# Where the gates' conditioning products run: out of the state-space scan, into the two normalisations

## The chip, the cores and the metric

One core of one Trainium2 chip runs the whole kernel. The metric is the device time of one execution in microseconds, taken as the median of several executions. Times inside the kernel come from one profiled execution and are counted from the start of its span.

## The reference, cut to what matters

One inference step of a one-layer decoder on a prompt of 512 tokens and 8 single-token samples, width 2048, all in fp32. A conditioning vector for the prompt and one for each sample (9 rows) give, by one product with `w_ada` (2048 x 12288, 96 MB), six vectors of 2048 for each row: shift, scale and gate for the attention half and for the expert half.

```python
def adaln(c, w_ada, b_ada):
    m = jax.nn.silu(c) @ w_ada + b_ada
    return jnp.split(m, 6, axis=-1)

    shift1, scale1, gate1, shift2, scale2, gate2 = adaln(c, w_ada, b_ada)
    h = modulate(rms_norm(x, norm1_g), shift1, scale1)
    q, k, v, q_idx, k_idx, w_idx, u = input_projection(h, w_in, q_gain, k_gain)
    a = attend(q, k, v, q_idx, k_idx, w_idx)
    s, h_re, h_im = s5_mixer(u, h0_re, h0_im, *ssm_params)
    mix = jnp.concatenate([rms_norm(a, attn_out_g), rms_norm(s, ssm_out_g)], axis=-1) @ w_out
    x = x + gate1[:, None, :] * mix
    h2 = modulate(rms_norm(x, norm2_g), shift2, scale2)
    x = x + gate2[:, None, :] * peer_ffn(h2, *peer_params)
```

`modulate(h, shift, scale)` is `h * (1 + scale) + shift`. The product is the same in both kernels; only when and in what pieces its columns are computed differs.

## The kernel before

The kernel is a sequence of stages. Each stage opens a block in which every engine (SP for transfers, TensorE, VectorE, ScalarE, GpSimd) has its own list of instructions, run in order; engines meet by semaphores, and no engine enters the next stage before all have left the last. Inside a stage SP issues transfers in order, and a `wait_ge` on SP holds back every transfer that is listed behind it.

**The conditioning product.** The class `Conditioning` (L212 on) computes `count` groups of W = 2048 columns of `w_ada`; group 0 is shift1, 1 scale1, 2 gate1, 3 shift2, 4 scale2, 5 gate2. A group has KD = 16 steps over the contracted dimension. A piece of weights holds KP = 2 steps (2 MB), and there are `nbuf` buffers for pieces. `load` (L237) issues all pieces on SP, each after `w_used` says that its buffer is free. `multiply` (L253) does given steps on TensorE: it waits for the piece and issues four matmuls of 32 columns of the array by 512 (L265; the profile shows each fp32 matmul as two rows, so 8 rows a step), and at a group's last step the bias (L273). `store` (L277) copies the sum on ScalarE (L282) and stores it in four parts (L287) to `m_rows` in memory, which later stages read.
The six groups are computed in three places:
- groups 0 and 1 alone in their own stage (`ada1`), before all else that needs them
- groups 2 and 3 beside the sample's selection (`ada4`, built in `beside`), with three buffers
- groups 4 and 5 in the scan of the state-space part (`ada2`, handed over as `guest`), with two buffers

**The normalisation**, `norm_modulate` (L316), runs twice: `norm1` before the input projection, `norm2` before the experts. SP loads shift, scale and gain, broadcast over 128 partitions (three transfers of 1 MB and two of 64 KB), and then the rows of x in five tiles (four of 128 tokens, one of 8) into two buffers; the load of tile t waits from t = 2 on for `x_used` to reach t - 1, which is set when VectorE has scaled tile t - 2. For each tile VectorE sums the squares (L385, L386), ScalarE takes the square root (L402), and VectorE takes the reciprocal (L388), scales (L389) and adds the shift (L392), which sets `h_ready`. TensorE then transposes the tile in 16 parts, four for each quarter (L416), ScalarE copies each quarter from PSUM into `hT` (L405), and VectorE keeps the rounding rest (L371, in `rests`). VectorE does `rests(t - 1)` after the shift of tile t. ScalarE's list is for each tile: the square root, then the four copies. So the square root of tile t + 1 stands behind the copies of tile t. In `norm2` GpSimd also stores each tile's rows (L360).

**The scan**, `ssm_scan` (L1522), has ST = 32 steps. GpSimd makes two tables of rotations for a step (L1568 to L1570, three operations each) up to three steps ahead. TensorE projects the input (L1590, one step ahead), adds the real and imaginary parts of the rotated input (L1600, L1601, called `sums`) and projects the state (L1581, called `outputs`). VectorE rotates the input (L1638, four operations, one step ahead), runs the recurrence (L1649, two), rotates back (L1655, four), takes the last column (L1657), and every fourth step adds the skip term (L1624). TensorE's order in step j is: inputs of j + 1, the guest's step j, sums of j, outputs of j - 1:

```python
            for j in range(ST):
                if j + 1 < ST:
                    inputs(j + 1)
                ada.multiply(pe, j * STEPS, STEPS)
                sums(j)
                if j >= 1:
                    outputs(j - 1)
```

With two groups the guest has 32 steps, one for each step of the scan (`STEPS` is 1).

Of the kernel before, what the change touches and what calls it, by code (L numbers as in the profile page):

```python
# [21 lines left out]
D = 2048  # L22
# [189 lines left out]
class Conditioning:  # L212
# [5 lines left out]
    KP = 2  # L218

    def __init__(self, nc, ctx, a, name, g0, g1, nbuf, cT, m_rows, ones):  # L220
        self.nc, self.cT, self.m_rows, self.ones = nc, cT, m_rows, ones
        self.g0, self.count, self.nbuf = g0, g1 - g0, nbuf
        st = Stage(nc, ctx, name)
        self.w = [st.sb(f"w{b}", [P, self.KP, self.W]) for b in range(nbuf)]
        self.bias = [st.sb(f"bias{b}", [P, self.CH]) for b in range(2)]
        self.row = [st.sb(f"row{b}", [P, self.CH]) for b in range(2)]
        self.ps = [st.ps(f"ps_m{b}", [P, 512]) for b in range(2)]
        self.w_loaded = [st.sem(f"w_loaded{b}") for b in range(nbuf)]
        self.bias_loaded = [st.sem(f"bias_loaded{b}") for b in range(2)]
        self.w_used = st.sem("w_used")  # L230
        self.summed = st.sem("summed")
        self.row_ready = st.sem("row_ready")
        self.row_stored = [st.sem(f"row_stored{b}") for b in range(2)]
        self.w_ada = a["w_ada"].rearrange("(k p) n -> p k n", p=P)
        self.b_ada = a["b_ada"].rearrange("(q n) -> q n", n=self.CH)

    def load(self, sp):  # L237

        per = KD // self.KP
        for piece in range(per * self.count):  # L240
# [75 lines left out]
def norm_modulate(nc, name, x_rows, gain, m_rows, shift_at, scale_at, hT, h_rows, ident):  # L316
# [4 lines left out]
    with ExitStack() as ctx:  # L321
# [18 lines left out]
        h_stored = st.dma_sem("h_stored")  # L340
        block = ctx.enter_context(nc.Block())

        @block.sync
        def _(sp):
# [5 lines left out]
            for t, (t0, n) in enumerate(TILES):  # L350
                if t >= 2:
                    sp.wait_ge(x_used, t - 1)
                sp.dma_start(x[t % 2][0:n, :], x_rows(t0, n)).then_inc(x_loaded[t % 2], 16)

# [44 lines left out]
        def _(act):  # L399
            for t, (t0, n) in enumerate(TILES):  # L400
                act.wait_ge(var_ready, t + 1)
                nc.scalar.activation(ss[0:n, 2:3], ss[0:n, 1:2], ACT.Sqrt).then_inc(std_ready, 1)  # L402
                for q in range(4):
                    act.wait_ge(h_turned, 4 * t + q + 1)
                    nc.scalar.copy(hT[:, 0, 4 * q:4 * q + 4, t0:t0 + n],  # L405
                                   ps[:, q, 0:4 * n].rearrange("p (k n) -> p k n", k=4)).then_inc(hT_copied, 1)

        @block.tensor
        def _(pe):
            for t, (t0, n) in enumerate(TILES):  # L410
                pe.wait_ge(h_ready, t + 1)
# [1110 lines left out]
def ssm_scan(nc, kept, hlast, ident, guest):  # L1522

    uT, sT, mag, low, high, bbT, cT = (kept[x] for x in ("uT", "sT", "mag", "low", "high", "bbT", "cT"))
    with ExitStack() as ctx:
# [24 lines left out]
        ada = guest(ctx)  # L1550
        STEPS = -(-KD * ada.count // ST)
        block = ctx.enter_context(nc.Block())

        @block.sync
        def _(sp):
            ada.load(sp)
# [17 lines left out]
        def _(pe):  # L1574
# [31 lines left out]
            for j in range(ST):  # L1606
                if j + 1 < ST:
                    inputs(j + 1)
                ada.multiply(pe, j * STEPS, STEPS)
# [54 lines left out]
        def _(act):  # L1664
            left = list(range(ada.count))
            for k in range(SW // P):
                while left and (left[0] + 1) * KD <= (4 * k + 5) * STEPS:
                    ada.store(act, left.pop(0))
                act.wait_ge(y_ready, k + 1)
                nc.scalar.activation(sT[:, k, 0:SEQ], y[:, :], ACT.Gelu_apprx_tanh).then_inc(s_ready, 1)  # L1670
            for c in left:
                ada.store(act, c)
            ada.stored(act)
# [1144 lines left out]
def build(nc, a, outs):  # L2818
# [23 lines left out]
    with ExitStack() as whole:  # L2842
# [7 lines left out]
        def modulation(ctx):  # L2850

            return Conditioning(nc, ctx, a, "ada2", 4, 6, 2, cT, m_rows, ones)

        with ExitStack() as ctx:
            hT = ctx.enter_context(nc.sbuf_tensor("hT", [P, 2, KD, NT], F32R))
            norm_modulate(nc, "norm1", x_rows, a["norm1_g"], m_rows, 0, D, hT, None, ident)
# [3 lines left out]
            with Together(nc) as both:  # L2860
                def beside():
                    project_rows(nc, "inp", hT, a["w_in"], proj, IN_COLS // 8, TILES[:NP_TILES], both, sets=1)

                    Conditioning.whole(nc, both, a, "ada4", 2, 4, 3, cT, m_rows, ones)
# [11 lines left out]
        with ExitStack() as ctx:  # L2876
            mixT = ctx.enter_context(nc.sbuf_tensor("mixT", [P, KD, NT], F32))
            with ExitStack() as inner:
# [5 lines left out]
                ssm_scan(nc, kept, hlast, ident, modulation)  # L2884
# [7 lines left out]
        with ExitStack() as ctx:  # L2892
# [3 lines left out]
            with ExitStack() as inner:  # L2896
                hT = inner.enter_context(nc.sbuf_tensor("h2T", [P, 2, KD, NT], F32R))
                norm_modulate(nc, "norm2", lambda t0, n: x2_rows[t0:t0 + n, :], a["norm2_g"], m_rows, 3 * D, 4 * D, hT, h2_rows, ident)
# [49 lines left out]
```

## Time and profile before

| | us |
|---|---|
| median of 3 runs | 4787.88 |
| lowest, highest | 4776.82, 4812.58 |
| the profiled execution's own time | 4789.62 |
| its span | 4787.8 |

The profile comes from one execution; instructions carry the line of the kernel that issued them. A row of the timeline has the start, the duration, the engine, the line, the operation with what it writes and reads, a count where equal instructions are merged, and in brackets how long the engine was idle before it and what ended that. A busy TensorE is not TensorE at its peak. The granted clock (PEclk) is the share of TensorE's full 2.4 GHz that it was allowed: 0.50 is 1.2 GHz. A row of busy time by stretch has the stretch, its length, then for TensorE (PE), its weight loads (PEld), VectorE (DVE), ScalarE (ACT) and GpSimd (POOL) the busy us and in brackets the number of instructions, then the granted clock, the mean busy share of the core's 16 DMA engines, and GB/s. Idle time of an engine that sets no end costs nothing.

### The profile page before, as it was taken

The page shows a single profiled execution, that of the slowest core. Times are in us where ns is not written, and L with a number is a line of the kernel's source. Part 1 is how long each engine was busy: PE and PEld are TensorE (multiplying, and loading weights), DVE is VectorE, ACT ScalarE, POOL GpSimd, SP SyncE. Part 2 cuts the span into 40 slices and gives each one's busy share as a digit, 9 for nine tenths or more (in the row PEclk, how much of TensorE's full clock was granted, in tenths as well). Part 3 has the DMA queues.
Part 4 walks back from the last instruction along what each step waited for, and adds up shares of the span by engine and source line. Part 5 has one row for each costly group of instructions (what it writes and reads, how often), then busy time and mean ns, then how long its engine had stood idle before and what let it go on. Part 6 is the DMA issues. An engine that isn't in the chain of part 4 may idle for free. (4 is left out here: it accounts for less than half of the span.)

```text
span 4787.8 us, 47160 instructions
## 1 busy us (share of the span) xinstructions
PE 3569.6 (75%) x14828; PEld 2354.0 (49%) x14828; DVE 3111.7 (65%) x4392; ACT 539.2 (11%) x963; POOL 1377.9 (29%) x1097
## 2 busy tenths in 40 slices
PE   4578994155399859849417886766799999999993
PEld 0257881132233357649416765322366666666660
DVE  0737999466687431159987887777766666566665
ACT  0432220122100121112101111000000000000000
POOL 0003440500166203223224342344332222222222
PEclk7778997557699879979758998888899999999996
DMA  8553445300222213242039999999999999899987
GB/s 328 175 166 93 118 151 237 93 9 9 70 103 106 76 44 112 100 147 71 18 155 381 422 422 389 409 394 401 402 397 377 376 376 379 342 375 378 372 326 283
DMA packets 304421, 1147.20 MB, mean 240 GB/s; under 512 B 43513, under 2 KB 116793, under 8 KB 202009
## 3 DMA queue, kind: packets, MB, share of 16 engines
q1 hardware_dynamic: 214170, 532.53, 30.6%
q0 software_dynamic: 81760, 572.78, 29.9%
q10 hardware_dynamic: 8368, 40.34, 2.2%
q8 instruction: 66, 1.08, 0.1%
q14 instruction: 57, 0.47, 0.0%
HBM read 1102.58 MB, written 47.17 MB: 240 GB/s over the span
## 5 line engine op out<-in xcount | busy, mean ns | idle before, releaser
L2562 PE MATMUL peer_ps_y<-peer_v,peer_w 128*128 128x512 f32 x2048 | 908.8, 605 | 223.4 <-DVE peer_w L2632 190.9
L2562 PEld LDWEIGHTS peer_ps_y<-peer_v,peer_w 128*128 128x128 f32 x2048 | 394.7, 194 | 728.2 <-issue 728.2
L2659 DVE SCALAR_TENSOR_TENSOR peer_acc<-peer_ring,peer_weight,peer_acc 128x2048 f32<-128x2048 f32 x256 | 601.4, 2349 | 95.2 <-DVE peer_acc L2642 64.1
L2575 PE MATMUL peer_ps_d<-dense_hT,peer_u 128*128 128x256 f32 x2688 | 583.6, 379 | 0.0
L2575 PEld LDWEIGHTS peer_ps_d<-dense_hT,peer_u 128*128 128x128 f32 x2688 | 510.7, 190 | 78.4 <-issue 10.1
L2383 PE MATMUL dgate_ps_h<-dense_hT,dgate_u 128*128 128x256 f32 x1408 | 332.9, 391 | 58.8 <-DMA dgate_u<-in_peer_u_tiles 58.7
L2542 POOL DMA_INDIRECT peer_ring<-in_peer_v,peer_place x256 | 321.3, 1255 | 125.8 <-POOL peer_place L2538 68.8
L488 PE MATMUL inp_ps<-inp_w,hT 128*128 128x458 f32 x1536 | 323.4, 372 | 23.5 <-POOL inp_w L469 17.6
L2657 DVE CUSTOM_DVE_ANT_0 peer_ring<-peer_ring,peer_h 128x2048 f32<-128x2048 f32 x128 | 293.4, 2292 | 60.0 <-DVE peer_acc L2642 33.8
L2357 DVE CUSTOM_DVE_ANT_0 dgate_ring<-dgate_ring,dgate_h 128x2048 f32<-128x2048 f32 x128 | 289.8, 2284 | 64.6 <-DMA dgate_ring<-in_peer_u,experts 64.4
L2642 DVE TENSOR_TENSOR peer_acc<-peer_acc,peer_ps_y 128x512 f32<-128x512 f32 x256 | 176.0, 688 | 229.7 <-PE peer_ps_y L2562 155.6
L2538 POOL COPY peer_place<-experts 128x3 int32 (+2 forms) x129 | 25.6, 198 | 1025.6 <-DVEq L2661 986.3
L2383 PEld LDWEIGHTS dgate_ps_h<-dense_hT,dgate_u 128*128 128x128 f32 x1408 | 268.8, 196 | 104.0 <-DMA dgate_u<-in_peer_u_tiles 69.1
L488 PEld LDWEIGHTS inp_ps<-inp_w,hT 128*128 128x128 f32 x1536 | 290.6, 190 | 56.1 <-issue 26.0
L2327 POOL DMA_INDIRECT dgate_ring<-in_peer_u,experts x128 | 200.3, 1565 | 267.2 <-DVE peer_dots L2357 247.5
L1987 PE MATMUL outp_ps<-outp_w,outp_mix 128*128 128x512 f32 (+1 forms) x960 | 225.2, 396 | 17.4 <-DVE outp_mix L2002 14.2
L2591 ACT ACTIVATE peer_hid<-peer_ps_d 128x256 f32<-128x256 f32 x84 | 32.3, 384 | 1633.6 <-PE peer_ps_d L2575 1633.6
L2542 POOL DMA_INDIRECT peer_ring<-in_peer_u,peer_place x128 | 196.6, 1536 | 60.8 <-POOL peer_place L2538 34.9
L1987 PEld LDWEIGHTS outp_ps<-outp_w,outp_mix 128*128 128x128 f32 (+1 forms) x960 | 161.9, 169 | 80.3 <-issue 19.0
L2112 PE MATMUL route_ps_q<-h2T,route_w 128*128 128x260 f32 x1536 | 187.9, 284 | 13.0 <-POOL route_w L2094 13.0
L2112 PEld LDWEIGHTS route_ps_q<-h2T,route_w 128*128 128x128 f32 x1536 | 186.3, 190 | 15.3 <-POOL route_w L2094 14.8
L469 POOL TENSOR_TENSOR inp_w<-inp_raw,inp_w 128x916 fp32r<-128x916 f32 x64 | 137.7, 2166 | 184.0 <-ACT inp_w L523 184.0
(381 smaller groups left out, 4513.6 us busy)
## 6 DMA issues: line engine op xcount, KB each, us to landing
peer_v<-in_peer_v SPq DMA_DIRECT2D x128, 1024.0 KB, 7.8
ada_w<-in_w_ada SPq DMA_DIRECT2D x48, 2048.0 KB, 14.5
peer_u<-in_peer_u_tiles SPq DMA_DIRECT2D x84, 1024.0 KB, 9.7
dgate_u<-in_peer_u_tiles SPq DMA_DIRECT2D x44, 1024.0 KB, 9.4
ins_raw<-in_w_in SPq DMA_DIRECT2D x64, 458.0 KB, 4.4
inp_raw<-in_w_in SPq DMA_DIRECT2D x64, 458.0 KB, 3.6
outp_raw<-in_w_out SPq DMA_DIRECT2D x32, 512.0 KB, 3.7
route_raw<-in_peer_w_q SPq DMA_DIRECT2D x32, 512.0 KB, 3.5
```

The lines of the kernel that those rows point to most:

```text
L488: last = nc.tensor.matmul(ps[0:n, e % sets, t, 0:CH], hT[:, x_part, k, t0:t0 + n], w[b][:, w_part, j, :], start=(k == 0 and part == 0), st ...
L1987: last = nc.tensor.matmul(ps[0:n, t, :], mix[:, x_part, k, t0:t0 + n], w[b][:, w_part, e, :], start=(k == 0 and part == 0), stop=(k == KD ...
L2112: last = nc.tensor.matmul(ps_q[n][e][:, 0:H], w[piece % NBUF][:, w_part, j, n * P:(n + 1) * P], hT[:, x_part, m * KP + j, e * H:(e + 1) * ...
L2327: pool.indirect_dma_start(ring[r][:, :], None, a["peer_u"], bass.IndirectOffsetOnAxis(ap=experts[:, 0, n:n + 1], axis=0)).then_inc(gathere ...
L2357: V.tensor_tensor_reduce(ring[r][:, :], ring[r][:, :], h[:, :], 1.0, 0.0, ALU.mult, ALU.add, dots[:, c:c + 1]).then_inc(used[r], 1)
L2383: ins = nc.tensor.matmul(ps_h[tile % 2][:, 0:DT], u[tile % NU][:, k, :], dense_hT[:, k, :], start=(k == 0), stop=(k == KD - 1))
L2542: pool.indirect_dma_start(ring[n % RING][:, :], None, table, bass.IndirectOffsetOnAxis(ap=place[:, half, n % HALF:n % HALF + 1], axis=0)). ...
L2562: last = nc.tensor.matmul(ps_y[q % 2 * DENSE + t][:, :], w[:, e, t * P:(t + 1) * P], v[q][:, e, :], start=(e == 0), stop=(e == FOUR - 1))
L2575: last = nc.tensor.matmul(ps_d[e % 2][:, 0:DT], u[e][:, k, :], hT[:, k, :], start=(k == 0), stop=(k == KD - 1))
L2642: own(V.tensor_tensor(region, region, ps_y[q % 2 * DENSE + t][:, :], ALU.add))
L2657: own(V.tensor_tensor_reduce(ring[r][:, :], ring[r][:, :], h[:, :], 1.0, 0.0, ALU.mult, ALU.add, dots_now[:, n:n + 1]))
L2659: own(V.scalar_tensor_tensor(out=acc[:, t, :], in0=ring[r][:, :], scalar=weight[:, t, bass.ds(i * SHARE + n, 1)], in1=acc[:, t, :], op0=AL ...
```

## The change

The guest leaves the scan. `norm_modulate` takes a guest of one group instead, with pieces of one step (KP = 1, 1 MB) and three buffers: group 2 in `norm1`, group 5 in `norm2`. The pair beside the sample's selection becomes groups 3 and 4.

In the normalisation SP issues the guest's pieces 0 to 2 ahead of its wait for the load of tile 2, 3 to 5 ahead of that for tile 3, 6 to 8 ahead of that for tile 4, and 9 to 15 after it. TensorE does four of the guest's 16 steps before it waits for the rows of each of tiles 0 to 3. ScalarE stores the guest's sum after all its copies and waits until it is stored.

```diff
-    KP = 2
-
-    def __init__(self, nc, ctx, a, name, g0, g1, nbuf, cT, m_rows, ones):
-        self.nc, self.cT, self.m_rows, self.ones = nc, cT, m_rows, ones
+
+    def __init__(self, nc, ctx, a, name, g0, g1, nbuf, cT, m_rows, ones, KP=2):
+        self.KP, self.nc, self.cT, self.m_rows, self.ones = KP, nc, cT, m_rows, ones
...
-    def load(self, sp):
+    def load(self, sp, first=0, pieces=None):
 
         per = KD // self.KP
-        for piece in range(per * self.count):
+        for piece in range(first, per * self.count if pieces is None else first + pieces):
...
-def norm_modulate(nc, name, x_rows, gain, m_rows, shift_at, scale_at, hT, h_rows, ident):
+def norm_modulate(nc, name, x_rows, gain, m_rows, shift_at, scale_at, hT, h_rows, ident, guest):
...
+        ada = guest(ctx)
+        SHARE = KD // NP_TILES
+        assert ada.count == 1 and ada.KP == 1
...
             for t, (t0, n) in enumerate(TILES):
                 if t >= 2:
+                    ada.load(sp, (t - 2) * ada.nbuf, ada.nbuf)
                     sp.wait_ge(x_used, t - 1)
                 sp.dma_start(x[t % 2][0:n, :], x_rows(t0, n)).then_inc(x_loaded[t % 2], 16)
+            done = (len(TILES) - 2) * ada.nbuf
+            ada.load(sp, done, KD - done)
...
+            ada.store(act, 0)
+            ada.stored(act)
 
         @block.tensor
         def _(pe):
             for t, (t0, n) in enumerate(TILES):
+                if t < NP_TILES:
+                    ada.multiply(pe, t * SHARE, SHARE)
                 pe.wait_ge(h_ready, t + 1)
...
-def ssm_scan(nc, kept, hlast, ident, guest):
+def ssm_scan(nc, kept, hlast, ident):
...
-        @block.sync
-        def _(sp):
-            ada.load(sp)
...
-                ada.multiply(pe, j * STEPS, STEPS)
                 sums(j)
...
-            left = list(range(ada.count))
             for k in range(SW // P):
-                while left and (left[0] + 1) * KD <= (4 * k + 5) * STEPS:
-                    ada.store(act, left.pop(0))
...
-            for c in left:
-                ada.store(act, c)
-            ada.stored(act)
...
-            norm_modulate(nc, "norm1", x_rows, a["norm1_g"], m_rows, 0, D, hT, None, ident)
+            norm_modulate(nc, "norm1", x_rows, a["norm1_g"], m_rows, 0, D, hT, None, ident,
+                          lambda c: Conditioning(nc, c, a, "ada3", 2, 3, 3, cT, m_rows, ones, 1))
...
-                    Conditioning.whole(nc, both, a, "ada4", 2, 4, 3, cT, m_rows, ones)
+                    Conditioning.whole(nc, both, a, "ada4", 3, 5, 3, cT, m_rows, ones)
...
-                ssm_scan(nc, kept, hlast, ident, modulation)
+                ssm_scan(nc, kept, hlast, ident)
...
-                norm_modulate(nc, "norm2", lambda t0, n: x2_rows[t0:t0 + n, :], a["norm2_g"], m_rows, 3 * D, 4 * D, hT, h2_rows, ident)
+                norm_modulate(nc, "norm2", lambda t0, n: x2_rows[t0:t0 + n, :], a["norm2_g"], m_rows, 3 * D, 4 * D, hT, h2_rows, ident,
+                              lambda c: Conditioning(nc, c, a, "ada6", 5, 6, 3, cT, m_rows, ones, 1))
```

## Rows read from the trace of the kernel before

**Rows 1.** The page, part 1: busy us (share of the span) xinstructions.

```profile
PE 3569.6 (75%) x14828; PEld 2354.0 (49%) x14828; DVE 3111.7 (65%) x4392; ACT 539.2 (11%) x963; POOL 1377.9 (29%) x1097
```

**Rows 2.** Busy time by stretch: first conditioning, first normalisation, scan, second normalisation.

```profile
9.70:96.00 86.30, 46.23 (x264) 8.32 (x264) 0.00 (x0) 0.59 (x1) 0.00 (x0) 0.83 0.94 390
102.00:170.40 68.40, 16.89 (x80) 15.10 (x80) 51.05 (x52) 12.01 (x26) 0.00 (x0) 0.50 0.30 111
1309.00:1612.00 303.00, 303.00 (x848) 91.89 (x847) 236.59 (x368) 5.00 (x8) 196.30 (x177) 1.00 0.26 98
...
2029.40:2097.40 68.00, 15.99 (x80) 14.81 (x80) 51.05 (x52) 10.84 (x25) 2.72 (x5) 0.60 0.47 174
```

**Rows 3.** Waits of VectorE, 1290 to 1632 us: total us, times, longest.

```profile
DVE scan_g L1649 <- PE scan_ps_f L1601: 58.6, 29, 3.8
```

**Rows 4.** Timeline of TensorE, one step of the scan: start us, us, engine, line.

```profile
1331.31 1.98 PE L1590 MATMUL scan_ps_u<-uT,ssm_bbT 32*128 32x512 f32 x4
1333.22 1.06 PE L265 MATMUL ada_ps_m<-ada_w,conditioning_T 128*32 128x512 f32 x8
1334.22 1.12 PE L1600 MATMUL scan_ps_f<-scan_m,ident 128*128 128x512 f32 x2
...
1341.40 1.12 PE L1590 MATMUL scan_ps_u<-uT,ssm_bbT 32*128 32x512 f32 x2
```

**Rows 5.** Timeline of VectorE in the scan, early and where it waits.

```profile
1331.21 3.72 DVE L1655 TENSOR_TENSOR scan_h<-scan_g,scan_turn 128x512 f32<-128x512 f32 x4
...
1340.56 3.73 DVE L1655 TENSOR_TENSOR scan_h<-scan_g,scan_turn 128x512 f32<-128x512 f32 x4
...
1470.08 2.33 DVE L1649 TENSOR_TENSOR_SCAN scan_g<-ssm_mag,scan_ps_f 128x512 f32<-128x512 f32 x2 [2.12 <-PE scan_ps_f L1601]
1472.55 2.50 DVE L1655 TENSOR_TENSOR scan_h<-scan_g,scan_turn 128x512 f32<-128x512 f32 x4
...
1475.54 0.75 DVE L1624 SCALAR_TENSOR_TENSOR scan_y<-uT,ssm_d,scan_ps_y 128x512 f32<-128x512 f32 x1 [0.22 <-DVE hlast L1657]
```

**Rows 6.** Timeline of GpSimd in the scan.

```profile
1340.95 1.59 POOL L1570 TENSOR_TENSOR scan_turn<-scan_tt 128x512 f32<-128x512 f32 x1
```

**Rows 7.** Timeline of the first conditioning stage.

```profile
9.72 0.40 SPq L246 DMA_DIRECT2D ada_w<-in_w_ada  x1
...
17.27 3.64 PE L265 MATMUL ada_ps_m<-ada_w,conditioning_T 128*32 128x512 f32 x16 [8.14 <-DMA ada_w<-in_w_ada]
...
73.49 3.53 PE L265 MATMUL ada_ps_m<-ada_w,conditioning_T 128*32 128x512 f32 x16 [3.04 <-DMA ada_w<-in_w_ada]
...
78.47 1.92 PE L265 MATMUL ada_ps_m<-ada_w,conditioning_T 128*32 128x512 f32 x16 [1.45 <-DMA ada_w<-in_w_ada]
```

**Rows 8.** Timeline of the first normalisation and the start of the next stage.

```profile
121.08 2.35 DVE L389 SCALAR_TENSOR_TENSOR norm_h<-norm_x,norm_ss,norm_amp_p 128x2048 f32<-128x2048 f32 x1
...
125.93 3.68 PE L416 MATMUL norm_ps<-ident,norm_h 128*128 128x128 f32 x16 [27.61 <-DVE norm_h L392]
...
130.56 2.35 DVE L389 SCALAR_TENSOR_TENSOR norm_h<-norm_x,norm_ss,norm_amp_p 128x2048 f32<-128x2048 f32 x1
...
140.83 2.35 DVE L389 SCALAR_TENSOR_TENSOR norm_h<-norm_x,norm_ss,norm_amp_p 128x2048 f32<-128x2048 f32 x1
...
156.75 3.65 PE L416 MATMUL norm_ps<-ident,norm_h 128*128 128x128 f32 x16 [6.62 <-DVE hT L371]
...
169.30 0.19 ACT L405 CAST hT<-norm_ps 128x32 fp32r<-128x32 f32 x1 [0.41 <-PE norm_ps L416]
...
170.38 107.80 SPq L460 DMA_DIRECT2D ins_raw<-in_w_in  x64
```

**Rows 9.** Timeline from the last copy of the conditioning stage to the normalisation.

```profile
98.38 0.59 ACT L282 COPY ada_row<-ada_ps_m 128x512 f32<-128x512 f32 x1 [41.21 <-PE ada_ps_m L273]
...
102.01 0.35 SPq L348 DMA_DIRECT2D norm_amp_p<-scratch_conditioning  x1
```

**Rows 10.** Timeline of GpSimd's queue in the second normalisation.

```profile
2053.98 0.59 POOL L360 DMA_DIRECT2D scratch_h<-norm_h  x1 [55.55 <-DVE norm_h L392]
```

More of the change, by code:

```diff
@@ L1549, in ssm_scan @@
         s_ready = st.sem("s_ready")
-        ada = guest(ctx)
-        STEPS = -(-KD * ada.count // ST)
         block = ctx.enter_context(nc.Block())
-        @block.sync
-        def _(sp):
-            ada.load(sp)
         @block.gpsimd
@@ L2848, in build @@
         Conditioning.whole(nc, None, a, "ada1", 0, 2, 4, cT, m_rows, ones)
-        def modulation(ctx):
-            return Conditioning(nc, ctx, a, "ada2", 4, 6, 2, cT, m_rows, ones)
         with ExitStack() as ctx:
             hT = ctx.enter_context(nc.sbuf_tensor("hT", [P, 2, KD, NT], F32R))
-            norm_modulate(nc, "norm1", x_rows, a["norm1_g"], m_rows, 0, D, hT, None, ident)
+            norm_modulate(nc, "norm1", x_rows, a["norm1_g"], m_rows, 0, D, hT, None, ident,
+                          lambda c: Conditioning(nc, c, a, "ada3", 2, 3, 3, cT, m_rows, ones, 1))
             project_rows(nc, "ins", hT, a["w_in"], proj, IN_COLS // 8, TILES[NP_TILES:])
```

## The prediction

> **What bounds the kernel now.** I read the page first, then the stretches, then the waits and the timeline of the stages that the diff touches. The page gives TensorE as the busiest engine over the whole, 75% of the span [rows 1]; that average says nothing of three short stages, so I went by stretches [rows 2]. The reader is to see there that the three stages touched differ in kind. The scan (1309 to 1612 us) has TensorE busy for all of its 303.00 us at the full clock, VectorE for 236.59, and a DMA share of 0.26: TensorE is the bound. The first and second normalisation (68.4 and 68.0 us) have TensorE busy for 16.89 and 15.99 us, VectorE for 51.05 in both, and a DMA share of 0.30 and 0.47: they look empty, but VectorE is three quarters busy, and the rest is a chain through other engines. The first conditioning stage runs at a DMA share of 0.94 and shows what a weight piece costs when transfers set the pace.
>
> In the scan VectorE waited 29 times for the sums of TensorE, 58.6 us in total [rows 3]. One step of TensorE is 10.09 us from L1590 to L1590, and the guest's product takes 1.00 us of it, from 1333.22 to 1334.22 [rows 4]. So the guest is wholly on the path there.
>
> **The scan: what is removed.** Without the product TensorE needs 10.09 - 1.00 = 9.09 us a step. VectorE is next. Where it waits for TensorE its step is 10.09 - 2.12 of waiting, about 8.1 us with the usual gap, and L1655 takes 2.50 us; early in the scan, where TensorE was not late, L1655 takes 3.73 and the step, from 1331.21 to 1340.56, is 9.35 us [rows 5]. The 1.2 us more fall where GpSimd is in its last operation of a table, at 1340.95 with 1.59 us [rows 6]; a wait of 2 us moves VectorE behind that operation, no wait puts it on top. Less work on TensorE takes the waits away, so the overlap comes back: the step becomes the larger of 9.09 and 9.35. That is 0.74 us less in 29 steps, 21.5 us. Seven steps also carry L1624, 0.75 us [rows 5], which TensorE's pace hides now; I take 0.4 of it as not hidden, since it also moves L1655 out of the overlap, 2.8 us in all. Gain: 19 us. Bounds: 16 us if all of L1624 shows (21.5 - 7 x 0.75); 31 us if the overlap stays away and TensorE keeps the pace (29 x 1.00, and 2 us for the two groups of 8 bias rows at the price of a step's 8). I take 19, because the early steps are the very regime that comes. The 32 MB of loads leave too; at a DMA share of 0.26 nobody waited for them, so 0.
>
> **The first normalisation: what is added.** Sixteen loads of 1 MB on SP's queue, 16 x 8 matmul rows on TensorE, 8 rows of bias, one copy and four stores on ScalarE. Two prices. A 2 MB piece from an idle queue took 17.27 - 9.72 = 7.55 us from issue to its first product, and in a full queue pieces followed each other by 4.98 us [rows 7]; so 2.5 us are fixed and 2.5 us is the price of a megabyte, 5.0 us for a lone 1 MB load. Sixteen rows took 3.53 us at the clock of 1.2 GHz and 1.92 at 2.4 [rows 7]; a step of 1 MB is half of that, 1.8 or 1.0 us. Granted was 0.50 in the first normalisation, 0.83 in the conditioning stage [rows 2].
>
> Then the order. TensorE does the guest's four steps before it waits for the tile's rows, and it runs in order, so the transposes stand behind the last of four loads. Behind the transposes stand ScalarE's four copies, behind these its square root for the next tile, and behind that VectorE's scaling: transposes at 125.93, scaling at 130.56 with 2.35 us [rows 8]. From the start of the transposes to the end of the next tile's scaling are 7.0 us, with nearly no slack. And at that end SP may issue the next row load and three pieces. So the loop closes: scaling done -> loads -> last product -> transposes -> scaling done.
> Tile 0: three pieces were queued early and land by 124.8 us, five row and broadcast megabytes after 102.01 being ahead of them (102.01 + 2.5 + 0.3 + 8 x 2.5). The scaling ends at 123.43 [rows 8]; then come the load of x and piece 3: two more megabytes in the full queue, landing at 130 to 131. With its product, the transposes start at 132.8 instead of 125.93: 6.9 us late, scaling of tile 1 done at 139.8.
> Tile 1 needs piece 7, third in a queue that has run dry: 2.5 + 3 x 2.5 = 10.0, the product 1.8, then 7.0: a round of 18.8 us, where it was 10.3 (130.56 to 140.83 [rows 8]). Tile 2 needs piece 11, again three megabytes behind the scaling (the sample rows are small): 18.8 and 0.3. Scaling done at 158.6, then 177.7.
> Tile 3: products 12 to 15 follow the transposes of tile 2, which end at 174.4; piece 15 can be issued when product 12 has freed its buffer, at 176.2, lands at 181.2, its product ends at 183.0, the bias rows at 184.9. The transposes were at 156.75 [rows 8]: 28 us late. The sample tile has no guest.
> After the last copy on ScalarE stand now its copy of the sum and the stores. In the conditioning stage, 98.38 to 102.01 are 3.6 us from such a copy to the next stage's first load [rows 9]; now 169.30 + 0.19 to 170.38 are 0.9 [rows 8]. That adds 2.8 us.
> Together 31 us at the slow clock. At the fast one five steps and the bias rows would save 0.8 to 0.9 each: 26 us. I take 29, nearer the slow end, as TensorE waits in each round. The Trainium skill (TensorE: Matmul & The Clock Gate, HAM oscillation) says that a short burst behind a DMA wait starts throttled again each round; this stage's 0.50 agrees, and by the rule alone the figure would be 31.
>
> **The second normalisation.** The same code with the same prices: 29 us. One thing more: each tile's rows are stored from GpSimd's queue, at 2053.98 for tile 0 [rows 10], 2.5 us behind the scaling, in the middle of the loads that now set the round. The store moves 1 MB over engines that the loads keep full, 2.5 us; for three tiles 7.5. From below it is 0, if it slips into the 2.5 us of latency. I take 7, as it starts after the loads' data has. The Trainium skill (DMA: Bandwidth & Descriptors, Queues, rings and completion order) has each engine take turns between queues by packets, which speaks for the full price. So 36 us.
>
> **Moved or free.** The pair beside the sample's selection stays two groups of columns (3 and 4 for 2 and 3): 0. In the normalisations the x loads are now behind SP's waits for freed buffers, but the buffers come free before the scaling ends (product 3 at 132.8 before 139.8): 0. The gates' rows are read in the output projection and at the very end, long after. Nothing else waits for the ends of the stores but the stage's end, counted above.
>
> **The sum.** -19 + 29 + 36 = +46 us. The profiled execution took 4789.6, its span being 4787.8; the median of the three runs is 4787.9, so the base is the same within 2 us: 4834 us, 0.96% slower. Ends: -31 + 26 + 26 = +21 and -16 + 31 + 38.5 = +54. A change of 1%, 48 us, is about what a measurement of this kernel can tell from none; the runs before lie from 4777 to 4813.
>
> **The rivals.**
> (A) The work is hidden in the normalisations, as their low DMA share suggests: they pay 2.8 us each, -19 + 6 = -13, 4775 us, not slower. It decides at one point: piece 7 would have to land before tile 1's rows are ready, 2.3 us after the scaling, but three megabytes stand there, 7.5 us and 2.5 of latency. For it speaks only that I may have misread what SP has issued by then. 0.05.
> (B) The scan stays bound by TensorE at 9.09 us, the overlap with GpSimd not returning: 12 us more gain, 4822 us. Against it: the early steps [rows 5]. 0.15.
> (C) The loads go slower than one in 2.5 us because each round starts with an empty queue and three megabytes are too few to fill it. The first piece took 7.55 us for two with its latency [rows 7], 3.8 each. At 3.5 us a megabyte, three in each of three rounds add 9 or 10 us to either normalisation: 4853 us. Against it: pieces in a row came at 2.5 us each even with gaps of TensorE between them. 0.17.
> (D) The forecast, as summed, with the clock anywhere between its levels. 0.60. The last 0.03 is for none of these.
>
> **Chances.** Half of D lies on either side of 4836 us; A, B and half of D are within 1%, with C and the other half of D slower. Faster by over 1% would need 48 us, and the whole gain of the scan is 31: 0.02. Within 1%: 0.50. Slower: 0.48. The range takes the ends +21 and +54, C, and the scatter of the runs: 4802 to 4862.
>
> **What would show it.** In the profile after: the scan's step at 9.3 to 9.4 us from L1655 to L1655 with L1655 at 3.7, waits for TensorE's sums nearly gone, 19 us less in the stage; both normalisations 29 and 36 us longer, with TensorE's transposes behind a wait for the guest's weights, VectorE's scalings 18 to 19 us apart in tiles 1 to 3 (over 20 in the second). Scalings still 10.3 us apart would make me wrong and A right; L1655 at 2.5 us would make it B; loads spread by more than 2.5 us each, C.

## The result and the profile after

| | before | after |
|---|---|---|
| median of 7 runs each, us | 4796.15 | 4840.29 |
| lowest, highest | 4776.82, 4812.58 | 4831.3, 4851.67 |
| profiled execution, its span | 4789.62, 4787.8 | 4851.04, 4849.2 |
| ratio after / before (95% interval) | | 1.0096 [1.0073, 1.012] |

The change costs 46 us of 4796 by the ratio, with an interval of 35 to 58 us (the two medians lie 44 apart). The after profile comes from an execution at the upper end of its runs: 61 us above the profiled one of before. So I read it by stage, each from the first transfer of SP (or, for the scan, first rotation of VectorE) to that of the next stage:

| stage | before | after | difference | predicted |
|---|---|---|---|---|
| first normalisation | 68.4 | 99.9 | +31.5 | +29 |
| scan | 333.1 | 310.5 | -22.6 | -19 |
| second normalisation | 68.0 | 106.7 | +38.8 | +36 |
| sum of the three | | | +47.7 | +46 |
| input projection with the selection beside it | 465.0 | 465.2 | +0.2 | 0 |
| gated output of the state-space part, behind the scan | 90.4 | 92.0 | +1.6 | 0 |

The rest of the 61 us lies in stages with the same code, among them 4.4 us in the stage that scores the cached keys for the sample and 3.7 us in attention, where this study's other profiles lie between 95.5 and 104.1 and between 367.6 and 378.1 us whatever the kernel.

The busy times by stretch, of after (columns as in [rows 2]): first normalisation, scan, second normalisation.

```profile
99.95:199.84 99.89, 41.65 (x216) 16.85 (x216) 51.05 (x52) 12.11 (x27) 0.00 (x0) 0.64 0.63 245
1357.00:1636.00 279.00, 270.85 (x593) 85.73 (x590) 261.55 (x363) 4.41 (x7) 196.97 (x172) 1.00 0.00 0
2047.00:2152.00 105.00, 42.30 (x216) 17.81 (x216) 51.05 (x52) 11.09 (x26) 2.71 (x5) 0.60 0.72 273
```

VectorE's 51.05 us in the normalisations are those of [rows 2]; 31.5 and 38.8 us of waiting were added around the same work. In the scan VectorE is now busy for 261.55 of 279 us, with TensorE idle at times: the bound has changed engines.

VectorE's wait for the sums, after, 1310 to 1650 us (58.6 us, 29 times in [rows 3]):

```profile
DVE scan_g L1651 <- PE scan_ps_f L1604: 3.9, 2, 2.9
```

The timeline of VectorE and GpSimd over three steps of the scan, after:

```profile
1385.13 2.33 DVE L1651 TENSOR_TENSOR_SCAN scan_g<-ssm_mag,scan_ps_f 128x512 f32<-128x512 f32 x2
...
1387.61 3.72 DVE L1657 TENSOR_TENSOR scan_h<-scan_g,scan_turn 128x512 f32<-128x512 f32 x4
1387.98 1.59 POOL L1573 TENSOR_TENSOR scan_turn<-scan_tt 128x512 f32<-128x512 f32 x1
...
1391.75 0.75 DVE L1626 SCALAR_TENSOR_TENSOR scan_y<-uT,ssm_d,scan_ps_y 128x512 f32<-128x512 f32 x1 [0.16 <-DVE hlast L1659]
...
1395.04 2.33 DVE L1651 TENSOR_TENSOR_SCAN scan_g<-ssm_mag,scan_ps_f 128x512 f32<-128x512 f32 x2
1397.52 3.44 DVE L1657 TENSOR_TENSOR scan_h<-scan_g,scan_turn 128x512 f32<-128x512 f32 x4
...
1404.10 2.33 DVE L1651 TENSOR_TENSOR_SCAN scan_g<-ssm_mag,scan_ps_f 128x512 f32<-128x512 f32 x2
...
1413.45 2.33 DVE L1651 TENSOR_TENSOR_SCAN scan_g<-ssm_mag,scan_ps_f 128x512 f32<-128x512 f32 x2
```

A usual step is 9.35 us (1404.10 to 1413.45) and its L1657 (L1655 of before) takes 3.7 us with GpSimd's last operation of a table on top. The step with the skip term (L1626, before L1624) is 9.91 us, and the one behind it 9.06: part of the 0.75 us is taken back, as its L1657 lasts only 3.44 us after the shift.

The timeline of the first normalisation, after: VectorE's scalings, the guest's products and the transposes on TensorE, and SP's transfers between two scalings:

```profile
119.42 2.35 DVE L394 SCALAR_TENSOR_TENSOR norm_h<-norm_x,norm_ss,norm_amp_p 128x2048 f32<-128x2048 f32 x1
...
129.32 1.94 PE L264 MATMUL ada_ps_m<-ada_w,conditioning_T 128*32 128x512 f32 x8 [3.25 <-DMA ada_w<-in_w_ada]
...
131.19 2.62 PE L425 MATMUL norm_ps<-ident,norm_h 128*128 128x128 f32 x16
...
134.86 2.35 DVE L394 SCALAR_TENSOR_TENSOR norm_h<-norm_x,norm_ss,norm_amp_p 128x2048 f32<-128x2048 f32 x1
137.30 0.33 SPq L356 DMA_DIRECT2D norm_x<-in_x_prompt  x1
...
137.67 1.74 SPq L245 DMA_DIRECT2D ada_w<-in_w_ada  x3
144.66 1.93 PE L264 MATMUL ada_ps_m<-ada_w,conditioning_T 128*32 128x512 f32 x8 [9.00 <-DMA ada_w<-in_w_ada]
...
147.14 1.94 PE L264 MATMUL ada_ps_m<-ada_w,conditioning_T 128*32 128x512 f32 x8 [0.55 <-DMA ada_w<-in_w_ada]
...
149.01 3.68 PE L425 MATMUL norm_ps<-ident,norm_h 128*128 128x128 f32 x16
...
153.64 2.35 DVE L394 SCALAR_TENSOR_TENSOR norm_h<-norm_x,norm_ss,norm_amp_p 128x2048 f32<-128x2048 f32 x1
...
156.41 16.01 SPq L245 DMA_DIRECT2D ada_w<-in_w_ada  x7
...
168.13 2.91 PE L425 MATMUL norm_ps<-ident,norm_h 128*128 128x128 f32 x16
...
172.05 2.35 DVE L394 SCALAR_TENSOR_TENSOR norm_h<-norm_x,norm_ss,norm_amp_p 128x2048 f32<-128x2048 f32 x1
...
175.56 1.06 PE L264 MATMUL ada_ps_m<-ada_w,conditioning_T 128*32 128x512 f32 x8 [1.41 <-DMA ada_w<-in_w_ada]
...
179.89 1.54 PE L264 MATMUL ada_ps_m<-ada_w,conditioning_T 128*32 128x512 f32 x8 [3.26 <-DMA ada_w<-in_w_ada]
...
183.22 3.67 PE L425 MATMUL norm_ps<-ident,norm_h 128*128 128x128 f32 x16
...
199.84 15.08 SPq L469 DMA_DIRECT2D ins_raw<-in_w_in  x10
```

One round is to be read from 134.86: scaled until 137.21, the row load and three pieces issued at 137.30 and 137.67, the second of the three (the guest's piece 7, the third megabyte behind the scaling) waited for until 147.14, 9.9 us after the scaling, its product, the transposes from 149.01, the next scaling from 153.64. That is 18.8 us where [rows 8] have 10.3. The seven transfers from 156.41 on are pieces 9 to 15; the last of them was issued at 172.10, and its product is the one at 179.89.

The timeline of the second normalisation, after:

```profile
2066.56 2.35 DVE L394 SCALAR_TENSOR_TENSOR norm_h<-norm_x,norm_ss,norm_amp_p 128x2048 f32<-128x2048 f32 x1
...
2085.86 2.35 DVE L394 SCALAR_TENSOR_TENSOR norm_h<-norm_x,norm_ss,norm_amp_p 128x2048 f32<-128x2048 f32 x1
...
2091.20 0.54 POOL L365 DMA_DIRECT2D scratch_h<-norm_h  x1 [18.97 <-DVE norm_h L397]
...
2101.49 1.94 PE L264 MATMUL ada_ps_m<-ada_w,conditioning_T 128*32 128x512 f32 x8 [2.99 <-DMA ada_w<-in_w_ada]
...
2107.34 2.35 DVE L394 SCALAR_TENSOR_TENSOR norm_h<-norm_x,norm_ss,norm_amp_p 128x2048 f32<-128x2048 f32 x1
...
2129.78 2.35 DVE L394 SCALAR_TENSOR_TENSOR norm_h<-norm_x,norm_ss,norm_amp_p 128x2048 f32<-128x2048 f32 x1
```

The rounds are 19.3, 21.5 and 22.4 us. With the store of 2091.20 in its way, the same piece came 13.3 us after the scaling's end at 2088.21, instead of 9.9.

### The profile page after: what moved, and what is told of

Same layout as the page of the kernel before. It is cut to its first block and busy times, and to the rows that moved or that the text cites. A ratio compares the mean times of both kernels' runs of the same rounds, so it can differ in the third digit from the quotient of the medians.

```text
span 4849.2 us, 47189 instructions
## 1 busy us (share of the span) xinstructions
PE 3605.4 (74%) x14828; PEld 2369.6 (49%) x14828; DVE 3139.4 (65%) x4392; ACT 537.9 (11%) x963; POOL 1383.0 (29%) x1097
## 5 line engine op out<-in xcount | busy, mean ns | idle before, releaser
L264 PE MATMUL ada_ps_m<-ada_w,conditioning_T 128*32 128x512 f32 x768 | 140.1, 853 | 181.6 <-DMA ada_w<-in_w_ada 181.0
```

## The experiments

Unless said otherwise a kernel differs from the kernel after. Where a kernel ran once, its time stands beside one run of the kernel before on the same chip; the stage lengths decide there. The scan's length repeats within 0.7 us over eight kernels with the same scan. A normalisation with the guest's four steps a tile and the store lay between 104.6 and 107.3 us, one without the store between 97.5 and 99.9.

**Is it the products or the transfers?** Two kernels take away one of them in both normalisations. First, nothing is loaded behind the third piece:

```diff
-        for piece in range(first, per * self.count if pieces is None else first + pieces):
+        last = per * self.count if pieces is None else first + pieces
+        for piece in range(first, last if self.KP == 2 else min(last, self.nbuf)):
...
-                pe.wait_ge(self.w_loaded[b], 16 * (piece // self.nbuf + 1))
+                pe.wait_ge(self.w_loaded[b], 16 * (piece // self.nbuf + 1) if self.KP == 2 else 16)
```

> The changed kernel, but in the two normalisations only the guest's first three pieces are ever loaded; the products of the later steps read these three again. It leaves out the later pieces' transfers, so the gates are computed from wrong weights; TensorE does all its rows. My theory (the transfers stand in the round scaling, loads, last product, transposes): the round becomes 16 transposes and four products on TensorE, 3.65 + 4 x 1.8 = 10.9 us instead of 18.8, and the first normalisation takes 77 us (68.4 before; +2 in tile 0, +0.6 in three rounds, +1.9 bias, +2.8 tail) instead of 99.9, the second also about 77 instead of 106.7. Rival (the products on TensorE are the cost, loads are hidden): both stay above 95 us.

4785.47 us, before 4801.85. The first normalisation took 72.4 us, the second 72.9. Without their transfers the sixteen steps cost 4 to 5 us a stage, where about 9 had been expected; the scalings of the tiles are 10.2 us apart, as before. In each round the four products end while VectorE is still at work (in the first normalisation TensorE idles 3.20 us before its transposes at 136.89), so they do not lengthen it.

```profile
131.23 2.35 DVE L395 SCALAR_TENSOR_TENSOR norm_h<-norm_x,norm_ss,norm_amp_p 128x2048 f32<-128x2048 f32 x1
141.41 2.35 DVE L395 SCALAR_TENSOR_TENSOR norm_h<-norm_x,norm_ss,norm_amp_p 128x2048 f32<-128x2048 f32 x1
151.58 2.35 DVE L395 SCALAR_TENSOR_TENSOR norm_h<-norm_x,norm_ss,norm_amp_p 128x2048 f32<-128x2048 f32 x1
```

Second, all pieces are loaded, but a step in the normalisations issues one of its four matmuls (two rows of eight):

```diff
-            for q in range(self.QUADS):
+            for q in range(self.QUADS if k == 0 or self.KP == 2 else 1):
```

> The changed kernel, but in the two normalisations each step after the first does only the first of its four matmuls (2 rows for 8), with all transfers and waits as they are. It leaves out three quarters of the guest's product. My theory: a round is 10.0 us of landing, 0.45 of product and 7.0 to the next scaling, 17.5 us instead of 18.8; the first normalisation takes 94 to 96 us instead of 99.9, the second 101 to 103 instead of 106.7. Rival (products are the cost): the first falls to about 75 us.

4847.01 us. The stages took 99.0 and 106.8 us, within 1 us of after, where 94 to 96 and 101 to 103 had been expected. The timeline of this kernel says why:

```profile
146.41 1.92 PE L264 MATMUL ada_ps_m<-ada_w,conditioning_T 128*32 128x512 f32 x2 [8.96 <-DMA ada_w<-in_w_ada]
148.90 1.91 PE L264 MATMUL ada_ps_m<-ada_w,conditioning_T 128*32 128x512 f32 x2 [0.57 <-DMA ada_w<-in_w_ada]
```

Two rows last 1.91 us as eight last 1.94: the four matmuls stand on four quarters of the array's columns and run side by side, so leaving three out saves no time. The kernel thus tests nothing about the product's own duration; what it shows is that the wait of 9 us stays. With the first kernel: the transfers make nearly the whole cost, 27.5 of 31.5 us in the first normalisation.

**Is the second normalisation's surplus the store?** The first normalisation gets the same store of each tile's rows from GpSimd's queue, into memory that nothing reads.

```diff
+    h1_rows = scratch("h1", [NT, D])
...
-            norm_modulate(nc, "norm1", x_rows, a["norm1_g"], m_rows, 0, D, hT, None, ident,
+            norm_modulate(nc, "norm1", x_rows, a["norm1_g"], m_rows, 0, D, hT, h1_rows, ident,
```

> The changed kernel with the store of each tile's rows (1 MB, from GpSimd's queue, as in the second normalisation) added to the first one. My theory (the store shares the DMA engines with the loads that set the round): the first normalisation grows from 99.9 us by 7, as the second is 7 longer than the first; the landing of pieces 7 and 11 comes 2.5 us later each. Rival (the store runs in idle time, and the second is longer for another reason, its x coming from scratch memory): 99.9 us stays within 1.

4857.1 us. The stage took 106.8 us, 6.9 more, and is as long as the second one in after (106.7; in this kernel 104.6). Its rounds of 18.8 and 18.4 us became 22.3 and 21.8; the first one grew only from 15.4 to 16.3:

```profile
137.72 2.35 DVE L394 SCALAR_TENSOR_TENSOR norm_h<-norm_x,norm_ss,norm_amp_p 128x2048 f32<-128x2048 f32 x1
...
160.01 2.35 DVE L394 SCALAR_TENSOR_TENSOR norm_h<-norm_x,norm_ss,norm_amp_p 128x2048 f32<-128x2048 f32 x1
...
181.76 2.35 DVE L394 SCALAR_TENSOR_TENSOR norm_h<-norm_x,norm_ss,norm_amp_p 128x2048 f32<-128x2048 f32 x1
```

So a store costs the first normalisation what the second has in surplus. Tile by tile the two do not agree: in after, the second normalisation's rounds are 3.9, 2.7 and 4.0 us longer than the first's and its last 3.2 shorter, where the store added here gave +0.9, +3.5, +3.3 and -0.35. The 3 us by which its first round exceeds what the store gave here are explained by no run.

**Does GpSimd's overlap set the scan's step?** GpSimd makes only the first three steps' tables; later steps read old ones.

```diff
-                for e, (x, z, op) in enumerate(((0, 1, ALU.subtract), (1, 0, ALU.add))):
+                for e, (x, z, op) in enumerate(((0, 1, ALU.subtract), (1, 0, ALU.add)) if j < 3 else ()):
```

> The changed kernel, but GpSimd computes the rotation tables of the scan only for its first three steps; later steps use these again. It leaves out GpSimd's work of 29 steps, so the state-space part is computed with wrong rotations. My theory (VectorE sets the pace, at 9.35 us a step, through the 1.2 us that GpSimd's tables add to its rotation back): L1657 takes 2.5 us in every step, TensorE sets the pace at 9.09 us, and the stage is 6 to 8 us shorter. Rival (the 9.3 us are TensorE's or VectorE's own, whatever GpSimd does): the stage stays within 1 us.

4821.85 us. The scan took 300.1 us, 10.3 less than after's 310.5. L1657 takes 2.50 us throughout, the step is 9.09 us, and VectorE waits for TensorE again. Expected were 6 to 8 us; beyond 0.26 us in each of some 27 steps (7.0), two of the first steps lost 1.2 us each and the skip term's 1.9 us are hidden, while the last step is 0.9 longer:

```profile
1447.45 2.33 DVE L1651 TENSOR_TENSOR_SCAN scan_g<-ssm_mag,scan_ps_f 128x512 f32<-128x512 f32 x2 [0.49 <-PE scan_ps_f L1604]
1449.93 2.50 DVE L1657 TENSOR_TENSOR scan_h<-scan_g,scan_turn 128x512 f32<-128x512 f32 x4
...
1456.55 2.33 DVE L1651 TENSOR_TENSOR_SCAN scan_g<-ssm_mag,scan_ps_f 128x512 f32<-128x512 f32 x2 [1.12 <-PE scan_ps_f L1604]
```

So both numbers of the forecast's "larger of 9.09 and 9.35" are there, one by itself in this kernel, the other in after.

The same edit in the kernel before is the control:

> The kernel before, but GpSimd computes the scan's rotation tables only for the first three steps, as in e_no_tables; it leaves out GpSimd's work of 29 steps, so the rotations are wrong. My theory (before, TensorE set the pace, and the overlap with GpSimd cost nothing once VectorE waited): the stage stays at 333 us within 2, though the same edit took 10 us from the changed kernel's stage. Rival (GpSimd's tables cost VectorE the same in both): the stage falls by 8 to 10 us.

4798.6 us, before 4790.88. The scan stage is 333.1 us, and from the first recurrence to the last both kernels need 309.07 us. VectorE waits longer instead, 63.9 us 31 times against 58.6. While TensorE was the bound the overlap cost nothing; the same work of GpSimd costs 10 us once TensorE is relieved. The 7.7 us in the totals of one run each do not lie in the scan.

**Is the guest's place in the scan part of its price?** Kernel before, with the product behind the sums that VectorE waits for:

```diff
-                ada.multiply(pe, j * STEPS, STEPS)
                 sums(j)
+                ada.multiply(pe, j * STEPS, STEPS)
```

> The kernel before, with TensorE's order in the scan changed: sums of step j first, then the guest's step. All is computed. My theory (TensorE is busy all the time there, so the guest's 1.00 us a step counts wherever it stands): the stage stays at 333 us within 2. Rival (the guest cost because it stood ahead of the sums that VectorE waits for, and removing it gained by place): the stage falls by 15 us or more, towards 310.

4784.03 us, before 4790.88. The scan took 327.6 us, 5.4 less. That is more than the 2 us that I had allowed. The waits are shorter but stay (35.1 us, 29 times), and so does the bound: 9.96 us a step from recurrence to recurrence against 10.09, for the product now takes 0.89 us of TensorE's list (1443.88 to 1444.77) where it took 1.00:

```profile
1443.88 1.06 PE L265 MATMUL ada_ps_m<-ada_w,conditioning_T 128*32 128x512 f32 x8
...
1444.77 3.60 PE L1581 MATMUL scan_ps_y<-scan_h,ssm_cT 128*32 128x512 f32 x8
```

The guest's place alone gives no more than these 5 us, as TensorE's sum of work sets the step; a quarter of what its removal gives.

**Scan alone.** The guests are left out of the normalisations; groups 2, 3 and 4 are computed beside the selection, group 5 not at all.

```diff
-        ada = guest(ctx)
+        ada = guest(ctx) if guest else None
...
-                if t < NP_TILES:
+                if ada and t < NP_TILES:
...
-    G2 = 5 * D
+    G2 = 4 * D
...
-                          lambda c: Conditioning(nc, c, a, "ada3", 2, 3, 3, cT, m_rows, ones, 1))
+                          None)
...
-                    Conditioning.whole(nc, both, a, "ada4", 3, 5, 3, cT, m_rows, ones)
+                    Conditioning.whole(nc, both, a, "ada4", 2, 5, 3, cT, m_rows, ones)
...
-                              lambda c: Conditioning(nc, c, a, "ada6", 5, 6, 3, cT, m_rows, ones, 1))
+                              None)
```

> The scan's half alone: no guest in the scan, none in the normalisations; beside the sample's selection run three groups (2, 3, 4) instead of two. It leaves out group 5, and the expert gate is read from group 4's columns. My theory: the scan's stage takes 310.5 us as in the changed kernel (333.1 before), both normalisations their 68 us, and the third group costs nothing, since in the kernel before that stage ended 49 us after its last conditioning product, waiting for VectorE's selection alone, and a group takes 41 us: 22 to 23 us less than before, ratio 0.995. Rival (taking 32 MB and 256 rows out of the scan gives nothing beyond the profile's own stage, or the third group delays the selection): the ratio is 1.00 or above.

4777.32 us against 4793.92, ratio 0.9959 [0.9943, 0.9974]. The scan took 310.3 us and both normalisations are back at 68.4 and 68.2. By the ratios, removing the product brings 20 us (expected were 22 to 23), and putting it into the normalisations costs 66.

**Is it the order of four steps against three pieces?** The guest does three steps ahead of each of the five tiles and its last one behind the last tile. Loads, bytes and buffers are the same.

```diff
-        SHARE = KD // NP_TILES
+        SHARE = ada.nbuf
...
-                if t < NP_TILES:
-                    ada.multiply(pe, t * SHARE, SHARE)
+                ada.multiply(pe, t * SHARE, SHARE)
...
+            ada.multiply(pe, len(TILES) * SHARE, KD - len(TILES) * SHARE)
```

> The changed kernel with one thing changed: TensorE does three of the guest's steps before each of the five tiles, and the last step after them, so that before tile t it needs no piece that SP may only issue once tile t has been scaled. Same bytes, same products, same buffers. My theory (the cost is the order, four products where three pieces are under way): the first normalisation takes 76 to 79 us instead of 99.9 (1.6 in tile 1, 4 for the last step and the bias at the end, 2.8 of tail), the second 78 to 84 instead of 106.7, as its stores stay in the way; the whole is 45 us faster than the changed kernel, within 5 us of the kernel before. Rival (16 MB more cost their time wherever they stand in such a stage): both stay above 93 us.

4799.94 us, ratio 1.0017 [1.0008, 1.0026]. The normalisations took 77.6 and 84.2 us: of the 70 us added by the guests, 45 are gone. The whole is 38 us under after by the ratios and 8 above before, where 45 and at most 5 had been expected. The first rounds are as short as before:

```profile
118.96 2.35 DVE L394 SCALAR_TENSOR_TENSOR norm_h<-norm_x,norm_ss,norm_amp_p 128x2048 f32<-128x2048 f32 x1
128.83 2.35 DVE L394 SCALAR_TENSOR_TENSOR norm_h<-norm_x,norm_ss,norm_amp_p 128x2048 f32<-128x2048 f32 x1
139.00 2.35 DVE L394 SCALAR_TENSOR_TENSOR norm_h<-norm_x,norm_ss,norm_amp_p 128x2048 f32<-128x2048 f32 x1
151.71 2.35 DVE L394 SCALAR_TENSOR_TENSOR norm_h<-norm_x,norm_ss,norm_amp_p 128x2048 f32<-128x2048 f32 x1
```

A tile's three steps now need only pieces issued one scaling earlier: those for tile 1 were issued from 121.77 on, and the last of their products, at 133.90, leaves the round at 10.2 us. This is the loop of the forecast, cut by an edit of the order alone.

**Where is there room?** Group 5 goes beside the sample's selection as a third group, group 2 stays in the first normalisation as in after.

```diff
-                    Conditioning.whole(nc, both, a, "ada4", 3, 5, 3, cT, m_rows, ones)
+                    Conditioning.whole(nc, both, a, "ada4", 3, 6, 3, cT, m_rows, ones)
...
-                              lambda c: Conditioning(nc, c, a, "ada6", 5, 6, 3, cT, m_rows, ones, 1))
+                              None)
```

> The changed kernel, but the expert gate's group 5 runs as a third group beside the sample's selection, and the second normalisation has no guest. All is computed. My theory: the second normalisation is back at 68 us, the stage beside the selection stays at 465 us, the first normalisation at 99.9: 38.7 us less than the changed kernel, 9 us more than before (ratio 1.002). Rival (the room beside the selection is not there): that stage grows by 30 us or more and the ratio stays near 1.008.

4798.74 us, ratio 1.0013 [1.0003, 1.0022]. The third group is hidden: the stage takes 464.5 us (before 465.0). Its product ends at 864.8, the next stage begins 10 us later:

```profile
863.75 1.06 PE L272 MATMUL ada_ps_m<-ada_bias,ones 1*32 1x512 f32 x8
...
874.74 0.30 SPq L1074 DMA_DIRECT2D sgat_pos<-scratch_positions  x1
```

The second normalisation is back at 68.4. The first, with the code of after, took 97.5 us and not 99.9; the account of the prediction below comes back to that.

**Both together.** Group 5 beside the selection; group 2 in the first normalisation with five buffers, eleven pieces issued ahead of the waits instead of nine, and three steps ahead of each tile but the fourth, which has four:

```diff
-        SHARE = KD // NP_TILES
+        SHARES = (3, 3, 3, 4, 3)
...
-                        ada.load(sp, (t - 2) * ada.nbuf, ada.nbuf)
+                        ada.load(sp, 0 if t == 2 else 3 * t - 4, 5 if t == 2 else 3)
...
-                              lambda c: Conditioning(nc, c, a, "ada3", 2, 3, 3, cT, m_rows, ones, 1))
+                              lambda c: Conditioning(nc, c, a, "ada3", 2, 3, 5, cT, m_rows, ones, 1))
```

> As the kernel with three groups beside the selection, and in the first normalisation the guest has five buffers, its first five pieces are issued before the wait for tile 2's load, the others three at a time, and TensorE does 3, 3, 3, 4 and 3 steps before the five tiles. All is computed. My theory: the first normalisation takes 71 to 74 us (tail 2.8, 0 to 3 in the tiles), all else as there: 17 to 20 us less than the kernel before, ratio 0.996. Rival (the loads in that stage cost as such): the first normalisation stays above 80 us and the ratio at 1.00.

4778.87 us, ratio 0.9968 [0.9956, 0.998]: faster than both kernels, 15 us under before (expected were 17 to 20) and 61 under after. The first normalisation takes 74.1 us (5.7 more than before), the second 67.8, the scan 310.6. Its rounds are 10.5, 10.2, 12.0 and 10.1 us; the first two:

```profile
120.29 2.35 DVE L394 SCALAR_TENSOR_TENSOR norm_h<-norm_x,norm_ss,norm_amp_p 128x2048 f32<-128x2048 f32 x1
...
130.76 2.35 DVE L394 SCALAR_TENSOR_TENSOR norm_h<-norm_x,norm_ss,norm_amp_p 128x2048 f32<-128x2048 f32 x1
...
140.93 2.35 DVE L394 SCALAR_TENSOR_TENSOR norm_h<-norm_x,norm_ss,norm_amp_p 128x2048 f32<-128x2048 f32 x1
```

## Why the prediction was right

The forecast was 4834 us, +46 on its base of 4788; measured were +46 by the ratio and 4840 by a median whose base had become 4796. The mechanism was right in all three stages. That the total agrees to the microsecond is partly luck, and closer than the interval of 35 to 58 us can tell: by the stages the scan gained 3.6 us more than forecast, and the normalisations lost 2.5 and 2.8 more. Step by step:

**The scan.** The step that decided was that VectorE, not TensorE, would set the new pace, at 9.35 us with L1655 on top of GpSimd. The after trace and the run without tables show it. The size was 3.6 us too small. From the first recurrence to the last before needs 309.07 us and after 287.35. The middle steps give 0.74 each, as forecast, but there are 27 of them and not 29 (the count of waits, which takes in the first recurrence and the last): 20.0. The skip term costs 9.98 + 8.99 - 2 x 9.35 = 0.27 a time, 1.9 in seven, where I had 2.8. Left out of the sum were the ends: the bias rows of the first group (that step was 11.08 us, 1.0 more than the others), the last step (9.03 to 6.24, 2.8 less, with product and bias gone and no table under way), and the first product, ahead of the first recurrence (0.9). I had the bias rows in the bound of 31 only.

**The first normalisation.** The chain was right in order and, for the rounds, in size. Two more megabytes behind the scaling of tile 0 put its transposes 6.9 us late; they are 7.3 late (131.19, with the stage starting 2.06 us earlier than before, against 125.93 in [rows 8]). The round was put at 18.8 us and is 18.8 and then 18.4, piece 7 coming 9.9 us after the scaling against 10.0. Tile 3's transposes were to be 28 us late and are 28.5 late (183.22), and the tail grew by 3.0 us, not 2.8: from the end of the last copy to SP's next load are 3.9 us where 0.9 were. That is +31.5.

The discount from 31 to 29 for a faster clock was not wrong by itself. The granted clock rose to 0.64 over the stage from 0.50, and some of it reached the path: the products that the first three tiles' transposes wait for still took 1.94 us (129.32, 147.14), but two of the three groups of transposes behind them took 2.62 and 2.91 us (131.19, 168.13) against 3.68, and from there to the next scaling are 3.67 and 3.92 us against 4.63. The term that was mis-sized is the last piece of weights. The sum had 5.0 us for a lone 1 MB load; piece 15 was issued at 172.10 and its product began at 179.89, 7.8 us later. The queue was not empty: piece 14 was still under way and had its product only at 175.56. A place 2.5 us behind it would have given 178.1, which explains 1.0 of the 2.8 us; the other 1.8 stay open. In the kernel with three groups beside the selection the same code took 97.5 us, 29.1 more than before. There the first three groups of transposes took 2.93, 2.45 and 1.97 us (after: 2.62, 3.68 and 2.91), and piece 15 came 6.9 us after its issue. So 29 and 31.5 are both figures of this code, apart by the clock of the transposes and by the last piece.

The rule that I quoted from the Trainium skill (TensorE: Matmul & The Clock Gate, HAM oscillation), that a burst behind a DMA wait starts throttled, agrees with the products at 129.32 and 144.66, which took 1.94 and 1.93 us behind waits of 3.25 and 9.00 us for weights; the one at 179.89, behind 3.26 us, took 1.54. The 0.50 of before, which I had called in agreement, was no test of it, as TensorE waited for VectorE there and not for a transfer [rows 8].

**The second normalisation.** The store was to cost 7 us; the two normalisations differ by 7.2 in what they gained, and the store in the other one costs 6.9. The choice near the upper end came out, but not as 2.5 us for each of three tiles: in neither normalisation do the rounds divide so, as the experiment with the store shows. That they come to 7 is partly luck.

**The rivals.** (A), that all is hidden, is out: TensorE waited 9.0 us for piece 6, and piece 7 came 9.9 us after the scaling where 2.3 would have been in time. The case is not far off in kind, though: with three steps a tile instead of four, most of it is hidden. (B), the scan at 9.09 us, is out in after and exists only without GpSimd's tables. (C), a slower megabyte, is out for the rounds: pieces came 2.5 us apart behind an empty queue (144.66 to 147.14). Only the last piece was slower.

**Moved or free.** Groups 3 and 4 for 2 and 3 cost 0.2 us, as expected. For the loads that left the scan nothing is left over in its account above, though no run removed them alone. Not expected are 1.6 us in the gated stage behind the scan (90.4 to 92.0). They are there in the kernel with only the place of the product changed, too (92.2), but not in the one that only drops the tables (90.2). No run tells why; it stays open.

## What to carry to other kernels

Work moved into a stage that looks empty is priced by its order there, not by the idle share: ask which transfer the in-order engine will stand behind, and whether that transfer can only be issued after the step that it holds up. If so, each round pays the whole trip from issue to landing. Let a round consume what the round before requested, no more: here three steps instead of four, with the same bytes, gave back 45 of 70 us in the two stages. And where relieving the busiest engine is the gain, count the next one at its slowest pace, with all its neighbours at work, and count the first and the last step by themselves.

## What the runs showed of the hardware

- Four fp32 matmuls of 32 columns on four quarters of the array last as long as one: eight rows 1.94 us, two rows 1.91 at the clock of 1.2 GHz; 1.06 and 1.04 at 2.4.
- VectorE loses beside GpSimd about what GpSimd's operation takes by itself. L1657, which reads two tensors in SBUF, went from 2.50 to 3.72 us under GpSimd's operation, which itself went from 1.27 to 1.59. In the step from 1406.58 one of its four operations carries most of that, with 1.75 us where the median of one is 0.68. L1640, with one input in PSUM, stayed at 2.48 while GpSimd worked. The Trainium skill (GPSIMD Engine Reference, the table row on SBUF interfaces) names VectorE instructions with two SBUF inputs as those that contend with GpSimd; this trace agrees.
- A store of 1 MB on another queue, issued 2.5 us after the loads, held a round up by 3.3 to 3.5 us (rounds of 18.8 and 18.4 became 22.3 and 21.8), but the first one, of 15.4, by 0.9.
- A 1 MB load issued while another was under way took 7.8, 7.0 and 6.9 us to its product in three kernels with the same first normalisation.
- The same product on TensorE held up its list for 1.00 us ahead of the sums and for 0.89 behind them.
